# Where the norms of the gate stage sit among the Silus, and which engine ends the last tile

### What is the reference?

```python
def rms_norm(x, g):
    y = x * lax.rsqrt(jnp.mean(x * x, axis=-1, keepdims=True) + EPS)
    return y * g

# layer 0
h = rms_norm(x, norm_0)
a_u, a_v, a_gate, b_x, b_gate = split(h @ w_in_0)
ya = spatial_gating_mixer(a_u, a_v, ...) * silu(a_gate)
yb = multiscale_pool_mixer(b_x, ...) * silu(b_gate)
x = x + concat([ya, yb]) @ w_out_0
# layer 1
q, k, v, gate = split(rms_norm(x, norm_1) @ w_in_1)
y = windowed_gqa(rope(q), rope(k), v, sink_1) * silu(gate)
x = x + y @ w_out_1
return rms_norm(x, final_norm)
```

### Which lines change?

In the gate stage: the sums of squares are added on VectorE alone (three of seven additions of groups 3 and 4 were on GpSimd), in the same order for all groups, and group 0 uses a ring buffer in place of the second accumulator. The norm of group 2 is emitted at gate (1, 3), where its column sum stood at (1, 4) and the rest at (0, 5); that of group 3 at (2, 2) instead of (2, 3) and (2, 4); that of group 4 at (3, 2) instead of (3, 2) and (3, 3). The idle matmuls go from 24 and 14 to 20, 6 and, at (0, 3), 6. Three weight blocks are loaded once the third part of XS2 has landed, not the first.

In the last tile: the second group of transposes writes PSUM bank 2 instead of the next projection bank. Two small steps of the statistic move from GpSimd to VectorE. Tile 16 is multiplied by the weight on VectorE in two halves ahead of its scaling, which ScalarE then does; it was one VectorE instruction.

```diff
-    RING = {1: 0, 2: 1, 3: 2, 5: 3, 6: 4, 7: 0}
+    RING = {1: 0, 2: 1, 3: 2, 4: 1, 5: 3, 6: 4, 7: 0}
     def n_sq(j, kc):
-        dst, dk = (SA[j % 2], f'sa{j % 2}') if kc == 0 else (SB, 'sb') if kc == 4 else (SQ[RING[kc]], f'sq{RING[kc]}')
+        dst, dk = (SA[j % 2], f'sa{j % 2}') if kc == 0 else (SB, 'sb') if kc == 4 and j else (SQ[RING[kc]], f'sq{RING[kc]}')
     def n_add(j, kc):
-        a, ak = (SB, 'sb') if kc == 5 or j > 2 and kc > 5 else (SA[j % 2], f'sa{j % 2}')
-        b, bk = (SB, 'sb') if kc == 4 else (SQ[RING[kc]], f'sq{RING[kc]}')
-        S.tt('pool' if j > 2 and kc < 4 else 'dve', a[:, 0:n], a[:, 0:n], b[:, 0:n], ALU.add, [ak, bk], [ak])
+        a, ak = (SB, 'sb') if j and kc == 5 else (SA[j % 2], f'sa{j % 2}')
+        b, bk = (SB, 'sb') if kc == 4 and j else (SQ[RING[kc]], f'sq{RING[kc]}')
+        S.tt('dve', a[:, 0:n], a[:, 0:n], b[:, 0:n], ALU.add, [ak, bk], [ak])
...
-        ops = (((0, 1), ()), ((2, 3), (1,)), ((4, 5), (2,)), ((6, 7), (5, 3, 4, 6, 7) if j < 3 else (3, 5, 6, 7, 4)))[part]
+        ops = (((0, 1), ()), ((2, 3), (1,)), ((4, 5), (2,)), ((6, 7), (5, 3, 4, 6, 7)))[part]
...
-    put(0, 0, lambda: warm(24))
-    put(0, 1, lambda: warm(14), lambda: n_col(1), lambda: n_rs(1), *hs(1, *range(8)), lambda: load_x(2, 'wbg1'),
-        lambda: w_rest(range(5, 8), 'xs2_0'))
+    put(0, 0, lambda: warm(20))
+    put(0, 1, lambda: warm(6), lambda: n_col(1), lambda: n_rs(1), *hs(1, *range(8)), lambda: load_x(2, 'wbg1'),
+        lambda: w_rest(range(5, 8), 'xs2_2'))
+    put(0, 3, lambda: warm(6))
     put(1, 0, *sums(2, 0), *sums(2, 1))
     put(0, 4, *sums(2, 2), lambda: load_x(3, 'xs2_2'))
     put(1, 1, *sums(2, 3))
-    put(1, 4, lambda: n_col(2), lambda: load_x(4, 'xs0_1'), small_loads)
-    put(0, 5, lambda: n_rs(2), *hs(2, *range(8)))
+    put(1, 3, lambda: n_col(2), lambda: n_rs(2), *hs(2, *range(8)), lambda: load_x(4, 'xs0_1'), small_loads)
...
-        put(j - 1, 6 - j, lambda j=j: n_col(j))
-        put(j - 1, 7 - j, lambda j=j: n_rs(j), *hs(j, *range(8)))
+        put(j - 1, 2, lambda j=j: n_col(j), lambda j=j: n_rs(j), *hs(j, *range(8)))
...
     def b_ytr_last(g, n):
-        p, pk = proj_bank()
+        p, pk = proj_bank() if g == 0 else (PB[2], 'pb2')
...
+    def b_gf16(h):
+        cs = slice(h * 512, h * 512 + 512)
+        S.tt('dve', X1[:, 15, cs], OB[0][:, cs], GF[:, cs], ALU.mult, ['ob0', 'gf'], ['x1_16'])
...
-        S.ts('pool', st, st, 1.0 / D, EPS, ALU.mult, ALU.add, [stk], [stk])
-        mid()
+        S.ts('dve', st, st, 1.0 / D, EPS, ALU.mult, ALU.add, [stk], [stk])
+        b_gf16(1)
         S.tt('dve', TGB[1][:], ob[:, 512:1024], GF[:, 512:1024], ALU.mult, ['obl1', 'gf'], ['tgb1'])
-        S.ts('pool', st, s2, 1.0 / D, st, ALU.mult, ALU.add, [stk, s2k], [stk])
+        S.ts('dve', st, s2, 1.0 / D, st, ALU.mult, ALU.add, [stk, s2k], [stk])
         S.tt('pool', st, st, MHALF[:, 0:1], ALU.pow, [stk, 'mhalf'], [stk])
+        s16, s16k = b_st['f16']
+        S.act(X1[:, 15, :], X1[:, 15, :], AF.Copy, ['x1_16', s16k], ['x1_16'], scale=s16)
+        S.dma('sp', out[14 * 128:15 * 128, :], X1[:, 15, :], reads=['x1_16'], writes=['out16'], sem='out0')
...
-            b_end(lambda: b_fin(Tq - 1))
+            b_gf16(0)
+            b_end()
```

More of the change, by code:

```diff
@@ L464, in build @@
         put(4, 2 * m + 1, lambda m=m: load_wv(m))
+    n_sq(0, 0)
     for kc in range(1, 8):
-        if kc == 1:
-            n_sq(0, 0)
         n_sq(0, kc)
[L470 to L473, removed]
+        n_add(0, kc)
     n_col(0)
@@ L923, in b_out_last, with b_end @@
             S.mm(p[:, :], HT1[1][:, c, :], W1[f'o{nb}'][:, c, :], c == 0, c == 7, [f'ytl{c // 2}', f'w1o{nb}_{c // 4}'], [pk])
-    def b_end(mid):
+    def b_gf16(h):
+        cs = slice(h * 512, h * 512 + 512)
+        S.tt('dve', X1[:, 15, cs], OB[0][:, cs], GF[:, cs], ALU.mult, ['ob0', 'gf'], ['x1_16'])
+    def b_end():
         ob = X1[:, 16, :]
```

### What does the profiler show before the change?

One profiled execution on the slowest core, in us unless ns is written; L12 is line 12 of the kernel. 1 busy time (PEld: TensorE's weight loads), 2 busy tenths in 40 slices (PEclk: granted clock), 3 DMA queues, 4 the chain that ended last, 5 costly groups with the idle time before them and its releaser, 6 DMA issues.

```text
span 761.0 us, 13499 instructions; the slowest of 8 cores (757.0 to 761.0 us)
## 1 busy us (share of the span) xinstructions
PE 720.7 (95%) x4202; PEld 348.0 (46%) x4280; DVE 448.2 (59%) x704; ACT 388.0 (51%) x672; POOL 182.3 (24%) x277
## 2 busy tenths in 40 slices
PE   1898999999999999999999999999999999999994
PEld 1543554444445555555444444444444444444442
DVE  4656328999952555555232123257677777777765
ACT  4576545657776333333121111176766677666773
POOL 1032011111622434433222111221211212112121
PEclk9899999999999999999999999999999999999999
DMA  8969164000000444503787261253344334333332
GB/s 203 224 201 146 21 102 74 0 1 1 0 1 1 84 84 84 99 14 111 217 264 127 57 111 32 48 115 59 80 87 88 73 102 91 87 88 74 101 74 84
DMA packets 73445, 66.79 MB, mean 88 GB/s; under 512 B 59424, under 2 KB 59936, under 8 KB 73376
## 3 DMA queue, kind: packets, MB, share of 16 engines
q1 hardware_dynamic: 66144, 43.02, 21.9%
q0 software_dynamic: 7232, 22.91, 17.5%
HBM read 66.41 MB, written 8.39 MB: 98 GB/s over the span
## 4 chain that ended last, share of the span: by engine, by line
PE 90%; DVE 4%; issue 3%; ACT 1%; DMA 1%; POOL 0%; DVEq 0%; SPq 0%; POOLq 0%; ACTq 0%
PE ps L151 90%; DVE HT L177 3%; DMA X<-xb 1%; ACT RS L157 1%; DVE ORAW L166 0%; DVE PTG L166 0%; POOL ST L173 0%; DVE OB L166 0%; DVE SA L166 0%; ACT JUNK L157 0%; ACT YB L157 0%; ACT VB L157 0%; DVEq L140 0%; ACT PTG L157 0%; DVE SG L177 0%
## 5 line engine op out<-in xcount | busy, mean ns | idle before, releaser
L151 PE MATMUL ps<-HT,WUG 128*128 128x512 bf16 (+1 forms) x624 | 129.3, 357 | 0.8
L157 ACT ACTIVATE PTG<-ps 128x1024 bf16<-128x1024 f32 x96 | 96.6, 1023 | 2.1 <-PE ps L151 2.0
L151 PEld LDWEIGHTS ps<-HT,WUG 128*128 128x128 bf16 x640 | 61.0, 98 | 54.4
L151 PE MATMUL ps<-HT,WBG 128*128 128x512 bf16 (+1 forms) x313 | 70.5, 377 | 11.2 <-DVE HT L177 10.6
L166 DVE TENSOR_TENSOR X<-ps,X 128x512 f32<-128x512 f32 x38 | 26.0, 691 | 88.9 <-PE ps L151 72.8
L157 ACT ACTIVATE JUNK<-X 128x1024 bf16<-128x1024 f32 (+1 forms) x20 | 20.3, 1014 | 104.8 <-DVE X L166 104.7
L151 PE MATMUL ps<-WO0A,YA 128*128 128x512 bf16 x283 | 67.1, 379 | 0.3
L151 PE MATMUL ps<-WO0B,YB 128*128 128x512 bf16 x282 | 67.1, 379 | 0.3
L166 POOL TENSOR_TENSOR M<-M,UC 128x512 f32<-128x512 f32 (+1 forms) x40 | 46.3, 1156 | 81.7 <-DVE M L177 66.9
L173 POOL TENSOR_SCALAR ST<-ST 128x1 f32<-128x1 f32 x53 | 18.6, 351 | 194.9 <-ACT JUNK L157 193.5
L151 PE MATMUL ps<-HT,WP 128*128 128x512 bf16 (+1 forms) x314 | 63.7, 359 | 0.3
(11 more groups left out here) (112 smaller groups left out, 1075.6 us busy)
## 6 DMA issues: line engine op xcount, KB each, us to landing
X<-xp SPq DMA_DIRECT2D x18, 512.0 KB, 9.0
XS<-xa SPq DMA_DIRECT2D x16, 512.0 KB, 9.1
out<-OB SPq DMA_DIRECT2D x15, 512.0 KB, 2.6
WUG<-wug POOLq DMA_DIRECT2D x8, 512.0 KB, 7.2
WBG<-wbg POOLq DMA_DIRECT2D x8, 256.0 KB, 8.1
WXT<-wxt POOLq DMA_DIRECT2D x4, 512.0 KB, 14.9
WV<-wv POOLq DMA_DIRECT2D x4, 512.0 KB, 5.3
WO0A<-wo POOLq DMA_DIRECT2D x4, 512.0 KB, 9.8
```

Source lines behind the costliest of these rows:

```text
L151: self.op('pe', lambda e: e.matmul(out, lhsT, rhs, start=start, stop=stop), reads, writes, signal)
L157: self.op('act', lambda e: e.activation(out=out, in_=in_, func=func, **kw), reads, writes)
```

### How long did it take before?

| what | value |
|---|---|
| median of 3 runs | 763.44 us (762.14 to 763.99) |
| profiled execution | 762.54 us, span of its slowest core 761.0 us |
| TensorE busy | 720.7 us, 95% of the span |
| VectorE / ScalarE / GpSimd busy | 448.2 / 388.0 / 182.3 us |
| chain that ended last | TensorE 90%, VectorE 4%, issue 3%, ScalarE 1%, DMA 1% |
| TensorE's waits in 0 to 150 us | 11.1 us once for the first sums (SA), 10.6 us in 8 waits for HT |

### What was predicted before the run?

TensorE bounds nearly all from about 82 us on, so gains come only where it stands still, in gate stage and tail: 1.2 + 0.3 + 1.0 + 2.6 + 1.3 + 0.7 = 7.1 us, so 756.3 us, range 752.0 to 759.8.

### Faster or slower?

The kernel now needs 0.98% less time.

The changed kernel takes 755.97 us (median of 5 runs) against 763.44 us before; the ratio is 0.9902, with a 95% interval from 0.9886 to 0.9917. The forecast was 756.3 us. The profiled execution took 755.03 us, and its slowest core is core 2 with a span of 753.5 us (before: core 6, 761.0 us).

A forecast was written before the change was run, and what follows sets the result against it.

The forecast's parts named there:

- 1.0 us for group 2: Gate stage: HT of group 2 begins about a Silu and a half earlier, so TensorE's wait of 1.01 us goes.
- 2.6 us for group 3: Gate stage: HT's writes, begun some 3 us earlier and unslowed, end TensorE's wait of 1.30 us and its equal behind.
- The clock behind that wait: Gate stage, after group 3's waits: the clock of 0.87 over 10 us should stay up, worth about 1.3 us.
- begun earlier and unslowed: Group 3's eight HT writes: some 3 us earlier, and 5.39 us instead of 8.43 without GpSimd adding.
- fit into VectorE's idle time: Gate stage: three more additions per group on VectorE, 0.69 us each, were to fit into its idle time.
- The start: Start of the gate stage: 1.2 us from group 1's earlier column sum and 0.3 us from group 0's additions.
- Group 1's column sum: Gate stage: with twelve fewer idle matmuls ahead it starts about 1.2 us earlier, and HT and TensorE with it.
- The 0.3 us for group 0's reordered additions: Start of the gate stage: group 0's shorter tail of additions may give 0.3 us.
- The loss of clock behind group 1: After group 1's matmuls, which trickle at HT's pace: some 3 us expected to stay lost, though it might not.
- The risk that the prediction named: Gate stage: three weight blocks, loaded later, may land after gate (0, 5) wants them; several microseconds late gives 766 us.
- The last tile: Tail: transposes no longer wait 0.70 us for the projection's bank; with the statistic on VectorE, 0.7 us in all.

### Why was the prediction right?

**The main cause: TensorE no longer waits for HT of groups 2 and 3, and its clock no longer falls behind that wait.** Two kernels that differ in the norms only (late with GpSimd's additions, or early with VectorE's), both with the weight blocks loaded early, took 760.29 and 754.67 us, 5.6 us apart, where the whole change gained 7.5. Their traces say how. TensorE's waits for HT after the first 22 us went from 5.0 to 1.4 us on nearly every core, 3.6 us; the prediction had summed 1.0 us for group 2 and 2.6 us for group 3. Behind the waits the granted clock was 0.96 over the 40 us from 60 to 100 us on six cores and 0.91 on two, and 1.00 on all cores without them: 0.04 x 40 = 1.6 us of full-speed work, and 3.6 us on the two.

**The clock behind that wait was one core's row.** The prediction put 1.3 us on it, from a clock of 0.87 over 10 us on the slowest core. In the kernel before, six of the eight cores lost no clock there; two had 0.96 over 60 to 100 us, 1.6 us, and those two were the slowest. So the term was right for the core that set the time, and for few others; and the 5.6 us are what the norms are worth with the start as changed, where all eight cores lost clock behind the wait when the norms were put back. The clock as a whole gave the slowest core more than that: its mean granted clock over the execution was 0.991 in the median of 26 executions of the kernel before, and 0.995 in that of four of the changed one. An estimate from these two means is 0.004 x 760 = 3 us, for the dips behind groups 1 and 3 together.

**For the waits, the place or the engine was enough; for the time, it was the place.** The prediction gave both as reasons at once, "begun earlier and unslowed". With early norms and the additions back on GpSimd the waits for HT stayed away, and the kernel took 755.78 us, not told apart from the whole change (ratios 0.9917 and 0.9902, with intervals that overlap). With late norms and the additions on VectorE the waits for HT stayed away too, since eight writes of HT took 5.39 us and not 8.43, but a wait of 1.47 us for the sums of group 4 came in their place on all cores, and the kernel took 758.19 us (0.9947, clear of 0.9902). The sentence that the additions "fit into VectorE's idle time" holds with early norms only. For group 2 the prediction named the place alone. But before the change GpSimd's additions had slowed its writes as well, to 7.42 us, and with late norms and the additions on VectorE they took 5.39 us and its wait of 1.01 us was gone. The row of VectorE in the kernel before, on core 6:

```profile
46.51 7.42 DVE L177 SCALAR_TENSOR_TENSOR HT<-XS,G0C,RS 128x512 bf16<-128x512 f32 x8 [7.75 <-ACT RS L157]
```

**GpSimd's additions slow VectorE by a fixed amount each.** Eight writes of HT took 5.39 us alone, and 6.41, 7.42 or 8.44 us in other groups, cores and runs: steps of 1.01 to 1.02 us. Where one whole addition of GpSimd (1.89 us) fell into the writes they took 6.41 us; where all three did, 8.43. The Trainium skill, "GPSIMD Engine Reference", section "1. Specifications", says that GpSimd shares its SBUF interfaces with VectorE and contends with VectorE instructions that have two SBUF inputs. HT's write has two, and the trace agrees, with 8.43 against 5.39 us.

**The start was 1.1 us and not 1.5.** Group 1's column sum was forecast 1.2 us earlier, behind fewer idle matmuls; its mean over the cores went from 24.10 to 23.03 us. With the old idle matmuls put back the kernel took 756.48 us, 0.5 us more, or 1.5 us by the ratios to the kernel before (0.9922 and 0.9902, with intervals that overlap). The 0.3 us for group 0's reordered additions was the term that failed: the first column sum began at 10.0 to 11.2 us on the eight cores before and at 9.8 to 11.0 after, and gate (0, 0) behind it waited for its weight block on five of the eight (until 16.76 us on the slowest), not for the sums.

**The loss of clock behind group 1 went on half the cores.** The prediction kept this loss, some 3 us, saying that it might go. Granted clock in 20 to 45 us was 0.93 or 0.86 on all cores before, and 1.00 on four and 0.93 on four after; in the five other kernels with the new idle matmuls it was 1.00 on four to six cores. The new idle matmuls did it (six ahead of gate (1, 0), and shorter runs before): with the old ones the clock was back at 0.93 and 0.86. Which core keeps its clock is not settled by anything in these traces. The time is that of the slowest core, so little of this loss is won back while some cores still have it.

**The risk that the prediction named was real, and small.** The weight blocks loaded later were waited for on three cores of the changed kernel after 22 us, 0.4, 0.7 and 2.2 us in total. With the early loads put back nothing waited for them and the kernel took 754.67 us, about 1.3 us less, which the times alone do not show (ratios 0.9886 and 0.9902, with intervals that overlap). In the kernel with late norms and GpSimd's additions the same late loads were waited for 4.6 us on the slowest core; it took 761.75 us, and 760.29 with early loads (0.9984 and 0.9963, whose intervals overlap too).

**The last tile gave 1.0 us and not 0.7.** From its first transposes to the end all cores now take 13.0 to 13.1 us, and took 14.0 to 14.1 (seven of eight). Of this, 0.86 us stands between the two groups of transposes, the second of which has another PSUM bank: they were 3.00 us apart (746.93 and 749.93) and are 2.14 us apart (740.43 and 742.57). The rest, 0.14 us, came behind them, where the statistic's steps on VectorE and tile 16's earlier weighting stand. No run puts the last tile back alone, so this is read from the two traces.

Together: the kernel with the old norms, GpSimd's additions and the early loads, but with the start and the last tile as changed, took 760.29 us, 3.1 us less than the kernel before beside it (763.36; by the interval, 1.7 to 3.9 us). The norms gave 5.6 us more, and the later loads took 1.3 back: 7.4 us of the measured 7.5. These three are steps from run to run and add up by themselves; what they show is how the gain divides. Of the 3.1 us, 1.1 at the start and 1.0 in the last tile are seen in the traces; the remaining 1.0 is of the size of the clock behind group 1, but was not isolated. The forecast of 7.1 us was right in its largest terms. That it came within 0.4 us is partly luck: two terms that it left out of the sum, the later loads and group 1's clock, had opposite signs.

### What carries over to other kernels?

A norm that feeds the next group's matmuls should be emitted so early that its last write lands before the first engine in line asks for it; read this from the wait ahead of the consumer, and count the clock that falls behind the wait together with it. When a change removes two causes of one wait, put each back alone: here either edit took the wait away, and only one of them did so without a new wait. Where the slowest of several cores is the metric, read clock and waits core by core: a loss that goes away on only some of the cores is hardly won back.

### What was not expected of the hardware?

Behind group 1, in the kernel before, TensorE's clock fell after matmuls that came one every 0.66 us, with pauses of 0.29 us between them (one of 1.42 us ahead of them on the slowest core before). After the change the same trickle kept the clock on four cores and lost it on four, in one execution. Late in the changed kernel, on core 2, pauses of 0.34, 0.63 and 0.47 us between short matmuls were followed by a clock of 0.93 in 490 to 515 us, and eight matmuls took 3.50 us; on core 5, with a clock of 1.00 in the same stretch, the same eight took 1.89 us behind a longer pause of 0.72 us. The timeline of TensorE on these two cores, core 2 first:

```profile
501.58 0.46 PE L151 MATMUL ps<-VV,PTG 128*128 128x65 bf16 x10 [0.34 <-DVE PTG L166]
502.67 0.52 PE L151 MATMUL ps<-VV,PTG 128*128 128x65 bf16 x12 [0.63 <-ACT ORAW L161]
504.25 3.50 PE L151 MATMUL ps<-W1kv,HT 128*128 128x512 bf16 x8 [0.47 <-DMA HT<-HB]
```

```profile
505.84 1.89 PE L151 MATMUL ps<-W1kv,HT 128*128 128x512 bf16 x8 [0.72 <-DMA HT<-HB]
```

That dip, 0.07 x 25 = 1.75 us, makes up most of the 2.2 us that core 2 lost against core 6 late in the kernel: core 2 began the first fold of weights, near the end of the gate stage, at 79.72 us and ended at 753.5 us; core 6 began it at 81.41 us and ended at 753.0 us.
